# Depthwise convolution of 31 taps: another split of the taps between TensorE and VectorE

### What is the reference?

```python
def conformer_conv(h, w_in, b_in, dw, dw_b, ln_g, ln_b, w_out, b_out):
    u = h @ w_in + b_in
    val, gate = jnp.split(u, 2, axis=-1)
    u = val * jax.nn.sigmoid(gate)
    u = causal_dwconv(u, dw) + dw_b          # 31 taps for each channel
    u = jax.nn.silu(layernorm(u, ln_g, ln_b))
    return u @ w_out + b_out
```

### What does the change do?

PE takes two taps instead of four in the first seven groups, DVE 29 instead of 27. In the last group PE takes eleven and DVE 20. The diagonals of the last group's taps 2 to 10 (18 of them) are written by ACT before that group's sigmoids, and the four of taps 0 and 1 behind the sigmoids as in the other groups. DVE's last group stands outside its loop, and the buffer of diagonals grows from 4 to 11 places for each half.

```diff
--- before.py
+++ after.py
@@ -31,8 +31,9 @@
 D_FF = 4 * D
 TAPS = 31
 PAD = TAPS - 1
-PE_TAPS = 4
+PE_TAPS, LAST_TAPS = 2, 11
 CONV_STEPS = 2 * (TAPS - PE_TAPS + 1)
+LAST_STEPS = 2 * (TAPS - LAST_TAPS + 1)
 LN_EPS, RMS_EPS = 1e-5, 1e-6
 ALPHA = 2 ** 0.25
 HEADS = 8
@@ -122,7 +123,7 @@
         B_hi, B_lo = B[:, 0], B[:, 1]
         upad = at("upad", o_z + 48 * KB, [P, 2, PAD + TOK])
         sig = at("sig", o_z + 51 * KB, [P, 2, TOK])
-        diag = at("diag", o_z + 53 * KB, [P, 2, PE_TAPS, P])
+        diag = at("diag", o_z + 53 * KB, [P, 2, LAST_TAPS, P])
 
         relu = at("relu", o_z + 48 * KB, [P, 4, TOK])
         sq = at("sq", o_z + 52 * KB, [P, 4, TOK])
@@ -530,23 +531,24 @@
                 nc.tensor.matmul(misc[h % 4][:, 0:384], rbB[:, h, :], cst[0:BUCKETS, C_HOT:C_HOT + 384],
                                  start=True, stop=True).then_inc(brow_ps, 1)
 
-            def taps(g):
+            def taps(g, n=PE_TAPS):
 
                 pe.wait_ge(brow_ok, HEADS)
-                pe.wait_ge(diag_ok, g * (2 * PE_TAPS) + 2 * PE_TAPS)
+                pe.wait_ge(diag_ok, g * (2 * PE_TAPS) + 2 * n)
                 for i in range(2):
                     pe.wait_ge(bank_free[2 + i], g + 2)
                     pe.wait_ge(conv_step, g * CONV_STEPS + (i + 1))
-                    for j in range(PE_TAPS):
+                    for j in range(n):
                         last = nc.tensor.matmul(misc[2 + i][:, 0:TOK], diag[:, i, j, :], upad[:, i, j:j + TOK],
-                                                start=(j == 0), stop=(j == PE_TAPS - 1))
+                                                start=(j == 0), stop=(j == n - 1))
                     last.then_inc(taps_ps, 1)
 
             with pe.Fori(1, 8) as g:
                 group(A_hi, A_lo, g, n_op["rms1"], 0, 1, swap, {1: lambda: taps(g - 1)})
-            taps(7)
+            taps(7, LAST_TAPS)
             pe.wait_ge(bank_free[0], 9)
-            column_means(bank[0], Z, lambda k: pe.wait_ge(conv_step, CONV_STEPS * (k // 2 + 1)), n_mean["lnc"])
+            column_means(bank[0], Z, lambda k: pe.wait_ge(conv_step, CONV_STEPS * (k // 2 + 1) if k < 14 else 7 * CONV_STEPS + LAST_STEPS),
+                         n_mean["lnc"])
             column_means(misc[1], T, lambda k: pe.wait_ge(n_sq["lnc"], k // 4 + 1), n_var["lnc"])
             groups(B_hi, B_lo, G_OUT, 4, n_op["lnc"], both=B)
 
@@ -844,6 +846,14 @@
                 act.wait_ge(n_out["rms1"], 2 * r + 2)
                 nc.scalar.copy(A_hi[:, 2 * r:2 * r + 2, :], T[:, 2 * r:2 * r + 2, :]).then_inc(n_hi["rms1"], 1)
 
+            def tap_diagonals(g, taps):
+
+                for i in range(2):
+                    for j in taps:
+                        nc.scalar.activation(diag[:, i, j, :], ident, ACT.Copy,
+                                             scale=dwT[:, bass.ds(2 * g + i, 1), j:j + 1].rearrange("p o j -> p (o j)")
+                                             ).then_inc(diag_ok, 1)
+
             def gates(g):
                 for i in range(2):
                     act.wait_ge(bank_done[i], g + 1)
@@ -854,11 +864,7 @@
                 if not (isinstance(g, int) and g == 0):
                     act.wait_ge(taps_ps, 2 * g)
                     act.sem_inc(passed, 1)
-                for i in range(2):
-                    for j in range(PE_TAPS):
-                        nc.scalar.activation(diag[:, i, j, :], ident, ACT.Copy,
-                                             scale=dwT[:, bass.ds(2 * g + i, 1), j:j + 1].rearrange("p o j -> p (o j)")
-                                             ).then_inc(diag_ok, 1)
+                tap_diagonals(g, range(PE_TAPS))
 
             ahead(0, 32, 64)
             gates(0)
@@ -875,6 +881,7 @@
                 ahead(g, (g + 1) * 32, (g + 2) * 32)
                 gates(g)
             ahead(7, 8 * 32, landed(8))
+            tap_diagonals(7, range(PE_TAPS, LAST_TAPS))
             gates(7)
 
 
@@ -1169,15 +1176,16 @@
                 return dwT[:, bass.ds(2 * g + i, 1), j:j + 1].rearrange("p o j -> p (o j)")
 
             dve.wait_ge(brow_ok, HEADS)
-            with dve.Fori(0, 8) as g:
+            def convolve(g, first, steps):
+
                 for i in range(2):
                     dve.wait_ge(bank_done[2 + i], g + 1)
                     dve.wait_ge(bank_free[i], g + 2)
                     V.scalar_tensor_tensor(upad[:, i, PAD:PAD + TOK], bank[2 + i][:, 0:TOK],
                                            VT[:, bass.ds(V_BV + i + 2 * g, 1)], sig[:, i, :], ALU.add, ALU.mult
                                            ).then_inc(bank_free[2 + i], 1)
-                for n in range(CONV_STEPS):
-                    j, i = n // 2 + PE_TAPS, n % 2
+                for n in range(steps):
+                    j, i = n // 2 + first, n % 2
                     z = Z[:, bass.ds(2 * g + i, 1), :].rearrange("p o t -> p (o t)")
                     partial = misc[i][:, 0:TOK]
                     if n < 2:
@@ -1193,7 +1201,11 @@
                     else:
                         dve.wait_ge(taps_ps, 2 * g + (i + 1))
                         V.tensor_tensor(z, z, misc[2 + i][:, 0:TOK], ALU.add).then_inc(conv_step, 1)
-                dve.wait_ge(conv_step, g * CONV_STEPS + CONV_STEPS)
+                dve.wait_ge(conv_step, g * CONV_STEPS + steps)
+
+            with dve.Fori(0, 7) as g:
+                convolve(g, PE_TAPS, CONV_STEPS)
+            convolve(7, LAST_TAPS, LAST_STEPS)
 
             centre("lnc", Z)
             reciprocal_root("lnc", misc[1], LN_EPS, n_var["lnc"])
```

### What did one profiled run look like?

How to read it: one execution, slowest core, us unless ns; L and a number is a source line. 1 busy time by engine, 2 the same in 40 slices (tenths; PEclk the granted TensorE clock), 3 DMA queues, 4 the chain that set the end, 5 groups by cost and what they waited for, 6 DMA issues and landing times.

```text
span 3001.5 us, 41725 instructions
## 1 busy us (share of the span) xinstructions
PE 2169.0 (72%) x12916; PEld 1939.1 (65%) x12916; DVE 2022.8 (67%) x3182; ACT 1049.7 (35%) x1504; POOL 2133.1 (71%) x1268
## 2 busy tenths in 40 slices
PE   5997899999999999999977000001111279999997
PEld 5997788888888879999877000001111268887785
DVE  2887333725334134464448999999999789888888
ACT  4343555454454543434332000000010154444443
POOL 3674688989888876777846676766767477777774
PEclk9998999999999999999989555555555599999998
DMA  5542455555555544554534899989999529999997
GB/s 176 161 154 98 139 188 182 193 192 187 189 187 188 191 167 145 188 162 147 185 103 148 353 371 357 402 351 361 385 391 380 217 70 340 331 325 318 312 323 258
DMA packets 231974, 713.73 MB, mean 238 GB/s; under 512 B 17417, under 2 KB 53825, under 8 KB 198721
## 3 DMA queue, kind: packets, MB, share of 16 engines
q1 hardware_dynamic: 168944, 364.43, 36.0%
q0 software_dynamic: 57344, 343.97, 30.0%
q10 hardware_dynamic: 5616, 4.46, 0.5%
HBM read 709.12 MB, written 3.67 MB: 237 GB/s over the span
## 4 chain that ended last, share of the span: by engine, by line
POOL 29%; issue 27%; DVE 24%; PE 16%; DMA 2%; POOLq 1%; DVEq 0%; ACT 0%; ACTq 0%; SPq 0%
POOL w_lo L373 20%; DVE rows L1473 17%; POOL vrows L412 6%; PE bank L468 3%; PE bank L469 3%; PE bank L470 3%; PE bank L463 2%; DMA vrows<-in_peer_v,vring 1%; POOL vring L406 1%; PE bank L465 1%; DVE onei L1495 1%; PE misc L752 1%; POOL onei L433 0%; DVE onehot L1439 0%; PE bank L771 0%
## 5 line engine op out<-in xcount | busy, mean ns | idle before, releaser
L373 POOL TENSOR_TENSOR w_lo<-raw,w_hi 128x1024 fp32r<-128x1024 f32 x496 | 1205.1, 2448 | 419.2 <-ACT w_hi L793 417.1
L793 ACT CAST w_hi<-raw 128x1024 fp32r<-128x1024 f32 x496 | 516.2, 1050 | 715.0 <-PE bank L465 405.9
L389 POOL DMA_INDIRECT rows<-in_peer_u,ering x256 | 466.6, 1823 | 222.5 <-DVE dring L1473 138.0
L1473 DVE CUSTOM_DVE_ANT_0 rows<-rows,hnat 128x2048 f32<-128x2048 f32 x256 | 569.0, 2288 | 12.6 <-ACT coefT L1052 6.2
L463 PE MATMUL bank<-B,w_hi 128*128 128x512 f32 x1280 | 450.4, 396 | 17.8 <-POOL w_lo L373 9.1
L463 PE MATMUL bank<-A,w_hi 128*128 128x512 f32 x1280 | 445.9, 393 | 0.0
L412 POOL DMA_INDIRECT vrows<-in_peer_v,vring x256 | 330.6, 1291 | 146.6 <-POOL vring L406 103.5
L468 PE MATMUL bank<-A,w_hi 128*128 128x256 f32 x1408 | 405.6, 288 | 15.0 <-DVE A L1107 9.1
L469 PE MATMUL bank<-A,w_hi 128*128 128x256 f32 x1408 | 401.8, 285 | 0.0
L470 PE MATMUL bank<-A,w_lo 128*128 128x256 f32 x1408 | 401.5, 285 | 0.0
L465 PE MATMUL bank<-B,w_lo 128*128 128x256 f32 x1280 | 359.7, 281 | 0.0
(11 more groups left out here) (240 smaller groups left out, 4049.5 us busy)
## 6 DMA issues: line engine op xcount, KB each, us to landing
raw<-in_mlp_w SPq DMA_DIRECT2D x128, 1024.0 KB, 5.1
v_raw<-in_peer_v SPq DMA_DIRECT2D x128, 736.0 KB
raw<-in_w_in SPq DMA_DIRECT2D x40, 1024.0 KB, 5.0
raw<-in_cc_w_in SPq DMA_DIRECT2D x64, 512.0 KB, 4.8
raw<-in_cc_w_out SPq DMA_DIRECT2D x16, 1024.0 KB, 5.0
raw<-in_w_out SPq DMA_DIRECT2D x16, 1024.0 KB, 5.1
raw<-in_peer_wq SPq DMA_DIRECT2D x16, 1024.0 KB, 5.1
rows<-in_peer_u,ering POOLq DMA_INDIRECT x256
```

The lines of the kernel that those rows point to most:

```text
L373: nc.gpsimd.tensor_tensor(w_lo[:, s % 4], raw[:, s // 2, 2 * (s % 2):2 * (s % 2) + 2, :], w_hi[:, s % 4].bitcast(F32), ALU.subtract).then_ ...
L389: pool.indirect_dma_start(rows[:, j, :], None, table, bass.IndirectOffsetOnAxis(ering[:, half, j:j + 1], 0)).then_inc(row_in[j], 16)
L793: nc.scalar.copy(w_hi[:, s % 4], raw[:, s // 2, 2 * (s % 2):2 * (s % 2) + 2, :]).then_inc(hi_done, 1)
L1473: V.tensor_tensor_reduce(out=rows[:, j, :], in0=rows[:, j, :], in1=hnat[:, t, :], scale=1.0, scalar=0.0, op0=ALU.mult, op1=ALU.add, accum_ ...
```

### How fast was the old version?

| what | value |
| --- | --- |
| median of three runs | 3015.19 us (3014.28 to 3015.48) |
| profiled execution: its own time, its span | 3003.3 us, 3001.5 us |
| busy over the span: PE, DVE, ACT, POOL | 72%, 67%, 35%, 71% |
| first `upad` of the convolution (DVE) | at 77.35 us |
| last instruction of the last group's projection (PE) | ends at 263.92 us |
| granted clock of PE, 82 to 267 us | 1.00 |
| variance sums (PE, L486, 32 instructions) | start at 291.42 us, take 9.29 us |
| first matmul of the next projection (PE, L463) | at 309.45 us |

### What happened to the run time?

The kernel needs nearly the same time, 0.45% less.

The changed kernel takes 3002.28 us (median of 16 runs, 2980.12 to 3011.06), the kernel before 3015.16 us in the same series (16 runs, 3009.34 to 3018.54). The ratio is 0.9955 with a 95% interval of 0.9943 to 0.9968: 12.9 us less, with 9.6 to 17.2 us as the interval. The forecast was 3002.0 us.

A forecast was written before the change was run, and what follows sets the result against it. TensorE was to pace the middle periods, then both engines, with TensorE ending the last group. 11.3 us plus 2 us, about 13 us off 3015.2 us, gave 3002.0 us; range 2998.0 to 3007.0 us.

The forecast's parts named there:

- The seven periods: First seven groups: four taps fewer on TensorE shorten the upad spacing from 26.49 to 24.9 us, returning about 11 us.
- 24.76 us for TensorE: Middle periods: TensorE's own period with four taps fewer, each tap costing 0.443 us, down from 26.49 us.
- 24.9 us for both engines together: Middle periods: VectorE's 24.60 us plus some tenths for turning its loop; period set by both engines.
- The late sigmoids: Start of last group: 18 diagonals written first, 5.5 us, make sigmoids end 4 to 5 us later against the projection.
- The last group: TensorE ends it: Last group: VectorE ends near 273.8 us, TensorE's last two means near 277.3 instead of 288.6 us.
- its price of 1.7 us: Last group's 22 taps: 9.8 us plus 1.7 us for the lowered clock.
- the length of the slow part: Last group's taps: after some 6 us idle, TensorE's first 3 to 4 us go at half speed.
- The row that the prediction named for it: Earlier trace, rows 3: TensorE ran at 0.58 of its clock 3 to 7 us after it fell idle.
- The step that failed: End of last group: last two means and variance sums run at full clock, giving about 2 us more.
- the 11.3 us: Gain up to the last two means, ending near 277.3 instead of 288.6 us; first term of the sum.
- shifts along: Everything behind the convolution is chained to it and moves earlier with it, so the kernel gains about 13 us.
- The way to a slower kernel: Last group: TensorE stays at 1.2 GHz, 36 taps and means take 31.9 us, kernel 3018.6 us; no separate chance given.

### Why was the prediction right in its sum, and where one step missed?

**The cause.** The gain comes from the first seven of the eight groups, a pipeline in which TensorE (the projection and its taps) set the pace for VectorE. Each of those seven periods lost four of TensorE's eight tap products. With the middle groups changed alone, the stretch from the first `upad` to the next projection fell from 232.10 to 222.81 us; the whole change makes it 219.96 us. With the last group changed alone it stayed, at 232.39 us. The last group's new split pays only on top of the other, 2.85 us. It does two things in both cases: the diagonals written early hold the last `upad` back (by 3.50 us alone, by 3.08 us on top of the other), and the work behind that `upad` gets shorter (by 3.21 us alone, by 5.93 us on top). Most of the difference is in the second. With two taps for each group half as many diagonals stand behind the sigmoids, so that TensorE's taps start 1.52 us behind `upad` instead of 2.68, and they take 11.76 us, not 12.71, as the clock is at half for 4.1 us of them, not 6.0. These two make 2.1 us.

**The seven periods: about 11 us.** The prediction took 24.76 us for TensorE and 24.9 us for both engines together. (Its own terms, 26.49 - 4 x 0.443, give 24.72 us; the 24.76 us are what was measured.) From the third group on `upad` came 25.06 us apart, set by VectorE, which idles 0.70 us at each turn of its loop. With the loop written out the period was 24.76 us. Still the 11 us held: the last projection ended 175.49 us behind the first `upad` instead of 186.57 us, 11.08 us earlier. TensorE kept its own 24.76 us for the first groups, because it entered them ahead of VectorE: the sigmoids of groups two to seven, which follow it, started 24.76, 24.76, 24.77, 24.80 and 25.06 us apart, so that lead was used up only in the last of these. The sum was right although the period was 0.16 us short.

**The late sigmoids: 4 to 5 us given back.** The prediction let the last group's sigmoids end 4 to 5 us later against the projection, behind the 18 diagonals that ScalarE writes first. Before, the last `upad` started 0.46 us ahead of the projection's end, now 4.00 us behind it: 4.46 us. Spreading the same 18 diagonals over ScalarE's idle time between its casts took 3.32 us off the stretch; the rest was hidden behind VectorE, which finished the seventh group only 0.25 us behind the projection's end.

**The last group: TensorE ends it.** The prediction had 17.5 us for VectorE (measured 17.32), the taps at half speed first, 11.5 us in all (11.76), and the last sums for the mean near 277.3 us (277.43, in a trace whose first `upad` is 0.4 us later). With TensorE kept busy by matmuls without use ahead of them, the taps took 9.74 us, 2.02 us less, and the stretch behind the last `upad` fell by 1.77 us. So the clock was rightly put on the path, and its price of 1.7 us was near; the length of the slow part, 3 to 4 us, was an assumption, and 4.1 us were measured. The row that the prediction named for it, a clock of 0.58 three to seven us into a gap, is a mixture of 1.00 and 0.50 in which TensorE ran nothing: it shows that the clock falls, not for how long work behind it is slow. The Trainium skill, in "TensorE: Matmul & The Clock Gate", Part 1, has this gate at two levels, 1.2 or 2.4 GHz, and says that its trace events show no step between them. The windows of one microsecond around this group agree, 0.50 or 1.00 but for those in which it changes; the 0.75 of a longer window is a mixture.

**The step that failed: the last sums for the mean "and the variance sums behind them then run at the full clock, which gives about 2 us more".** The mean's sums did, and were in the 11.3 us already. The variance sums took 8.66 us instead of 9.29: 0.6 us. TensorE stood still for 2.88 us ahead of them, the granted clock went down to 0.50 about 280 us, and they ran at half speed for their first 3.0 us, until 283.3 us; those of the kernel before did so for 4.3 us. The same idle time is in the trace of before (2.81 us, with the clock low already), and that such a gap would leave the clock up was assumed without a row.

**The total.** 11.3 + 2 us were forecast for the stretch; it gained 12.14 us, the kernel 12.9 us (9.6 to 17.2). That 3002.0 meets 3002.28 so closely is in part luck: single executions of the changed kernel lie between 2980 and 3011 us. That all behind "shifts along" is not quite so either: in the two profiled executions the lead was 11.74 us at the next projection and 9.3 us by the first weighted sum of the last stage, and where those 2.4 us went was not followed. The way to a slower kernel, a clock at 1.2 GHz through the last group, did not come: it rose some 4 us after the taps had started.

### What carries over to other kernels?

Where two engines share a job in a pipeline, write down each one's work for a period and move work until they meet; the new pace is that of the slower one with its loop's turn added, but a slower follower costs nothing until the lead of the other is used up. In the last round, which has no next one to hide behind, look at what stands between the last input and the first consumer: work moved "early" in an engine's program is early only if it stands ahead of the waits, in the idle time between them. Count on a fall of TensorE's clock behind each gap of a length at which the trace has shown one: here gaps of 2.0, 2.9 and 5.5 us had one, and the one of 1.6 us had none.

### What did the hardware show unexpectedly?

The turn of VectorE's loop costs some half a us here: VectorE idles 0.70 us at each turn, 0.28 us where the next group stands behind the loop, and 0.12 us (226.55 to 226.67 us) between two groups with the loop written out. The Trainium skill, "Advanced Engine Details and Errata", Control Flow Timing, gives some 51 ns for a branch and 108 ns for one with a comparison. The 0.42 to 0.58 us measured here are longer, but writing the loop out also fixes the operands' addresses, and how the time divides was not tried.

The clock's fall can come behind the gap. With the diagonals spread, TensorE had idled only 2.02 us ahead of the last taps, which started at 255.19 us, and it fell while they were running, as windows of that kernel show (stretch and length, PE busy, PEclk, DMA share, GB/s):

```profile
255.00:256.00 1.00, 0.81 (x4) 1.00 0.54 209
256.00:257.00 1.00, 1.00 (x5) 0.65 0.00 0
...
258.00:259.00 1.00, 1.00 (x4) 0.50 0.00 0
259.00:260.00 1.00, 1.00 (x5) 0.64 0.00 0
```

With two taps on TensorE in the first seven groups and four in the last it was the same: behind a gap of 2.01 us the 16 tap instructions took 5.38 us, where the kernel before needs 3.69 us for them behind a gap of 1.62 us. With the diagonals spread the last group's taps took 11.42 us, against 11.76 us behind a gap of 5.52 us and 9.74 us behind one of 0.19 us: shortening the gap to 2 us saved hardly any of the clock's cost, closing it saved all.
